# Sums of squares of the differential heads as two rounded matmuls, at other places in TensorE's order

## The edit

The square is stored twice, once as float32 and once rounded to fp32r; VectorE subtracts the two, and the sum over 64 elements is two fp32r matmuls, of the rounded square and of the remainder. The query's sum stands between part 1 and part 2 of the key's product instead of ahead of it; the key's sum stands behind the fourth transposing and part 1 of the value's product instead of ahead of both. On VectorE the third head block's mixing comes ahead of the weight remainder `split(u + 2)`, on ScalarE the fourth copy ahead of the rounding `hi(u + 3)`. The constant table has one more 128x128 block.

```diff
-EXACT = ["ident", "neg_from", ..., "pick"]
+EXACT = ["ident", "neg_from", ..., "pick", "pairs64"]
...
                 def qk_square(n, j):
                     act.wait_ge(evac, n.of(3, v0 + j + 1 + CREDIT))
                     act.activation(q_sq[:, :], q_raw[j][:, :], ACT.Square).then_inc(df_sq, 1)
+                    act.activation(q_sq_hi[:, :], q_raw[j][:, :], ACT.Square).then_inc(df_sq, 1)
...
                     keep_turned(n, 2)
                     if not last:
                         qk_square(n + 1, 1)
+                    keep_turned(n, 3)
+                    if not last:
                         hi(u + 3)
-                    keep_turned(n, 3)
-                    if not last:
                         qk_scale(n + 1, 1)
...
+                def qk_square_rest(n, j):
+
+                    dve.wait_ge(df_sq, n.of(4, 2 * j + 2))
+                    dve.tensor_tensor(q_sq_lo[:, :], q_sq[:, :], q_sq_hi[:, :].bitcast(f32), ALU.subtract).then_inc(df_sqlo, 1)
...
                     maxima(n, 2)
                     if not last:
+                        qk_square_rest(n + 1, 0)
                         qk_turn(n + 1, 0)
                     maxima(n, 3)
+                    mix(n, 2)
                     if not last:
                         split(u + 2)
-                    mix(n, 2)
                     mix(n, 3)
                     if not last:
                         qk_scaled(n + 1, 0)
                         qkv_tile(n + 1, 1)
                         qk_parts(n + 1, 1)
+                        qk_square_rest(n + 1, 1)
                         qk_turn(n + 1, 1)
                         split(u + 3)
...
                 qk_parts(At(0), 0, False)
+                qk_square_rest(At(0), 0)
                 qk_turn(At(0), 0)
                 qk_scaled(At(0), 0)
                 qkv_tile(At(0), 1)
                 qk_parts(At(0), 1)
+                qk_square_rest(At(0), 1)
                 qk_turn(At(0), 1)
...
                 def qk_sum(n, j, ahead=True):
 
-                    pe.wait_ge(df_sq, n.of(2, j + 1))
                     if j and ahead:
                         pe.wait_ge(df_p, n.of(8, -2))
-                    pe.matmul((ob, S[0])[j][:, :], table("ones64"), q_sq[:, :], start=True, stop=True).then_inc(df_sum, 1)
+                    pe.wait_ge(df_sq, n.of(4, 2 * j + 2))
+                    pe.matmul((ob, S[0])[j][:, :], table_r("pairs64"), q_sq_hi[:, :], start=True, stop=False)
+                    pe.wait_ge(df_sqlo, n.of(2, j + 1))
+                    pe.matmul((ob, S[0])[j][:, :], table_r("pairs64"), q_sq_lo[:, :], start=False, stop=True).then_inc(df_sum, 1)
...
                         pe.wait_ge(df_o, n.of(3, 1))
+                        linear(n + 1, 1, (0, 1))
                         qk_sum(n + 1, 0)
-                        linear(n + 1, 1)
+                        linear(n + 1, 1, (2,))
                     else:
                         begin_out(1, 1, (0, 1))
                     turn_diff(n, 2)
                     if not last:
                         linear(n + 1, 2, (0,))
+                    turn_diff(n, 3)
+                    if not last:
+                        linear(n + 1, 2, (1,))
                         qk_sum(n + 1, 1)
-                    turn_diff(n, 3)
-                    if not last:
-                        linear(n + 1, 2, (1,))
                     weigh(n, last)
```

More of the change, by code:

```diff
@@ L34 @@
 TABLES = ["ident", "ones", "ones64"]
-EXACT = ["ident", "neg_from", "neg_before", "hide_sb", "hide_diff", "hide_causal", "keep_ssd", "pick"]
+EXACT = ["ident", "neg_from", "neg_before", "hide_sb", "hide_diff", "hide_causal", "keep_ssd", "pick", "pairs64"]
 T_RC = len(TABLES) * P
@@ L65, in shape_tables @@
         "ones64": k // 64 == q // 64,
+        "pairs64": k // 64 == q // 64,
     }
@@ L247, in three_blocks @@
         o_sq, o_rs, o_n = (new(f"o_{k}", [P, SEQ]) for k in ("sq", "rs", "n"))
+        q_sq_hi, q_sq_lo = new("q_sq_hi", [P, SEQ], f32r), new("q_sq_lo", [P, SEQ], f32r)
         new = place(0)
@@ L359, in three_blocks @@
         df_sq, df_sum, df_rs, df_gain, df_qk = sem("df_sq"), sem("df_sum"), sem("df_rs"), sem("df_gain"), sem("df_qk")
+        df_sqlo = sem("df_sqlo")
         df_osq, df_osum, df_ors, df_o = sem("df_osq"), sem("df_osum"), sem("df_ors"), sem("df_o")
@@ L646, in head @@
                         qk_square(n + 1, 1)
-                        hi(u + 3)
                     keep_turned(n, 3)
                     if not last:
+                        hi(u + 3)
                         qk_scale(n + 1, 1)
@@ L1823, in head @@
                         linear(n + 1, 2, (0,))
-                        qk_sum(n + 1, 1)
                     turn_diff(n, 3)
@@ L1827, in head @@
                         linear(n + 1, 2, (1,))
+                        qk_sum(n + 1, 1)
                     weigh(n, last)
```

## What the kernel has to compute

```python
def rms_norm(x, g):
    xf = x.astype(jnp.float32)
    y = xf * lax.rsqrt(jnp.mean(xf * xf, axis=-1, keepdims=True) + EPS)
    return (y * g.astype(jnp.float32)).astype(x.dtype)

def diff_mixer(h, positions, w_in, w_out, q_g, k_g, ..., sub_g, layer_idx):
    q, k, v = jnp.split(jnp.einsum('bsd,de->bse', h, w_in), 3, axis=-1)
    q = rms_norm(q.reshape(b, s, DIFF_HEADS, 2, DIFF_HEAD_DIM), q_g)
    k = rms_norm(k.reshape(b, s, DIFF_HEADS, 2, DIFF_HEAD_DIM), k_g)
    q1 = partial_rope(q[..., 0, :], positions)
    ...
    o = differential_attention(q1, q2, k1, k2, v, lam)
    o = rms_norm(o.reshape(b, s, DIFF_HEADS, DIFF_V_DIM), sub_g) * (1.0 - lam_init)
    return jnp.einsum('bse,ed->bsd', o.reshape(b, s, DIFF_HEADS * DIFF_V_DIM), w_out)
```

## Baseline

| | before |
|---|---|
| timed, median of 3 | 2266.86 us |
| profiled execution's own time | 2269.47 us |
| its span | 2267.7 us |
| TensorE matmul busy | 2208.1 us (97%) |
| VectorE busy | 1388.4 us (61%) |
| ScalarE busy | 799.1 us (35%) |
| TensorE's share of the chain that ended last | 84% |
| mean granted clock of TensorE | 0.992 |

### Profiler output for the unedited kernel

One profiled execution on the slowest core, in us unless ns is written; L12 is line 12 of the kernel. 1 busy time (PEld: TensorE's weight loads), 2 busy tenths in 40 slices (PEclk: granted clock), 3 DMA queues, 4 the chain that ended last, 5 costly groups with the idle time before them and its releaser, 6 DMA issues.

```text
span 2267.7 us, 28496 instructions
## 1 busy us (share of the span) xinstructions
PE 2208.1 (97%) x10128; PEld 1746.0 (77%) x10128; DVE 1388.4 (61%) x2096; ACT 799.1 (35%) x1166; POOL 0.2 (0%) x4
## 2 busy tenths in 40 slices
PE   7999999999999999899999999999999999999998
PEld 5777688888886666688888877777788888888886
DVE  5666565555447777654554466587865557888743
ACT  4444432222224555322222223447732323222222
POOL 0000000000000000000000000000000000000000
PEclk9999999999999999999999999999999999999999
DMA  4111133333332111233333332222233332333332
GB/s 130 47 55 56 38 98 97 92 96 96 93 104 62 50 55 56 65 93 100 94 93 97 94 82 73 57 67 64 66 98 99 97 96 86 102 95 99 94 97 88
DMA packets 368642, 188.29 MB, mean 83 GB/s; under 512 B 8968, under 2 KB 368313, under 8 KB 368569
## 3 DMA queue, kind: packets, MB, share of 16 engines
q1 hardware_dynamic: 368569, 187.30, 28.8%
HBM read 185.18 MB, written 2.10 MB: 83 GB/s over the span
## 4 chain that ended last, share of the span: by engine, by line
PE 84%; DVE 9%; ACT 4%; issue 3%; DVEq 0%; ACTq 0%
PE lin L1634 75%; PE S L1658 1%; DVE dmax L1007 1%; PE ob L1689 1%; PE S L1671 1%; ACT w_hi L521 1%; PE ob L1783 1%; DVE conv L1293 1%; PE S L1676 1%; PE S L1661 1%; PE S L1899 1%; DVE prob L1020 0%; ACT L772 0%; DVE w_lo L892 0%; PE ob L1927 0%
## 5 line engine op out<-in xcount | busy, mean ns | idle before, releaser
L521 ACT ACTIVATE w_hi<-raw 128x1024 fp32r<-128x1024 f32 x361 | 381.3, 1056 | 823.0 <-PE lin L1634 811.3
L892 DVE TENSOR_TENSOR w_lo<-raw,w_hi 128x1024 fp32r<-128x1024 f32 x361 | 440.9, 1222 | 203.6 <-ACT w_hi L521 202.8
L1634 PE MATMUL lin<-h_hi,w_hi 128*128 128x512 f32 x1928 | 496.3, 399 | 3.4 <-DVE exact L1524 2.8
L1634 PE MATMUL lin<-h_lo,w_hi 128*128 128x512 f32 x1928 | 480.7, 391 | 0.0
L1634 PE MATMUL lin<-h_hi,w_lo 128*128 128x512 f32 x1928 | 478.2, 390 | 0.0
L1634 PEld LDWEIGHTS lin<-h_hi,w_hi 128*128 128x128 f32 x1928 | 359.9, 189 | 91.5 <-issue 13.3
L1634 PEld LDWEIGHTS lin<-h_hi,w_lo 128*128 128x128 f32 x1928 | 361.0, 188 | 74.7 <-issue 0.5
L1634 PEld LDWEIGHTS lin<-h_lo,w_hi 128*128 128x128 f32 x1928 | 359.0, 188 | 73.7 <-issue 0.5
L1634 PE MATMUL lin<-gu_hi,w_lo 128*128 128x512 f32 x528 | 131.4, 389 | 0.0
L1634 PE MATMUL lin<-gu_lo,w_hi 128*128 128x512 f32 x528 | 131.4, 389 | 0.0
L1634 PE MATMUL lin<-gu_hi,w_hi 128*128 128x512 f32 x528 | 131.4, 389 | 0.0
(11 more groups left out here) (320 smaller groups left out, 2218.4 us busy)
## 6 DMA issues: line engine op xcount, KB each, us to landing
raw<-in_w_in_dram SPq DMA_DIRECT2D x108, 512.0 KB, 3.8
raw<-in_w_gate_dram SPq DMA_DIRECT2D x44, 512.0 KB, 3.8
raw<-in_w_up_dram SPq DMA_DIRECT2D x44, 512.0 KB, 3.8
raw<-in_ffn_up_dram SPq DMA_DIRECT2D x44, 512.0 KB, 3.8
raw<-in_w_down_dram SPq DMA_DIRECT2D x32, 512.0 KB, 3.8
raw<-in_w_out_dram SPq DMA_DIRECT2D x24, 512.0 KB, 3.8
raw<-in_ffn_down_dram SPq DMA_DIRECT2D x16, 512.0 KB, 3.9
raw<-in_w_down_dram SPq DMA_DIRECT2D x16, 384.0 KB, 3.3
```

What stands on the lines that cost most here:

```text
L521: act.activation(w_hi[u.slot][:, :, :], raw[u.slot][:, :, :], ACT.Copy).then_inc(hi_ready, 1)
L892: dve.tensor_tensor(w_lo[u.slot][:, :, :], raw[u.slot][:, :, :], w_hi[u.slot][:, :, :].bitcast(f32), ALU.subtract).then_inc(lo_ready, 1)
L1634: ins = pe.matmul(acc, (wh, wh, wl)[part][:, k, :], (hi, lo, hi)[part][:, k0 + k, :], start=first and part == 0 and k == 0, stop=last and ...
```

## Measured

Change in run time: -0.27%.

| | before | after |
|---|---|---|
| median of 11 timed runs | 2266.82 us | 2259.78 us |
| lowest and highest | 2261.16, 2269.59 | 2256.04, 2264.18 |
| profiled execution's span | 2267.7 us | 2258.8 us |
| TensorE, VectorE, ScalarE busy | 2208.1, 1388.4, 799.1 us | 2204.3, 1397.0, 806.8 us |

The ratio is 0.9973 (95% interval 0.9964 to 0.9982), 4.1 to 8.2 us faster, around a difference of 7.0 us in the medians. The page after the change has TensorE's matmuls 3.8 us less busy (span, then busy times; the last line is the chain that ended last).

A forecast was written before the change was run, and what follows sets the result against it. TensorE was taken to set the time in the head loop, with VectorE deciding after the change. Terms: -6.1 us in seven heads, +1.4 ahead of the loop, +0.1 for the copy, -4.6 us, so 2262.3 us, within 2259.8 to 2265.5.

The forecast's parts named there:

- A float32 sum costs 1.0 us of TensorE and two rounded matmuls 0.46 us: On TensorE in the head loop: replacing the float32 matmul by two rounded ones saves 0.54 us a sum.
- In a head the key's remainder decides: In each loop head: key's remainder ends at 750.9, TensorE waits about a microsecond, weighting starts 0.9 us earlier; seven heads give 6.1 us.
- Ahead of the loop 1.4 us are lost: Before the loop nothing hides the remainders: the key's sum ends at 697.8 against 696.45, giving back 1.4 us.
- The longer constant copy costs perhaps 0.1 us: At the kernel's start: the longer constant copy adds perhaps 0.1 us.
- The slower outcome: Before the key's sum: second square and remainders come 2.0 us late against 1.0 saved, seven heads, about 2275 us; slower's chance 0.07.
- a saving of 0.54 us for each sum: On TensorE: a float32 sum's 1.0 us replaced by two rounded matmuls of 0.46 us together.
- 0.69 us of VectorE for each remainder: On VectorE: each remainder is new work of 0.69 us, priced by like operations there.

## Looking back

### Why the prediction was right, and what it left out

The main cause of the gain is the order of the work, and the rounding works against it. With the new places alone and float32 sums the kernel was 12.0 us faster than before (2252.44 against 2264.40 us, ratio 0.9942); with the rounding alone it was 12.1 us slower (2276.53 against 2264.40, ratio 1.0055). Together they gave the measured 7.0 us (2266.82 to 2259.78, interval 4.1 to 8.2). The two do not simply add up: on top of the new places the rounding cost about 5 us (12.0 less 7.0), and on the old ones 12.1 us. With the old places TensorE waited 1.50 us in a head for the query's remainder; with the new ones two parts of the key's product stand in front, and it did not wait for it at all.

The prediction was 2262.3 us, 4.6 us faster, in a range of 2259.8 to 2265.5; the measured median is 2259.78, at its lower edge. That it is not outside is chance in part; the stages below show about 5 us of gain, close to the forecast. Point by point:

- *A float32 sum costs 1.0 us of TensorE and two rounded matmuls 0.46 us.* About so. In the trace the rounded pair of the query takes 0.47 us (738.55 to 739.02). The float32 sum took 1.00 us in its old place and 0.88 us in the new one with the places alone (737.08 to 739.79, less 1.83 us for the product part behind it). "FP8 and Floating Point Precision" in the Trainium skill, section "TensorE Precision Notes", says that true float32 takes four passes through the array; here 0.88 us over the 0.23 us of one rounded matmul is 3.8, so the trace agrees.
- *In a head the key's remainder decides, TensorE waits for it about as long as before for the square, and the weighting starts 0.9 us earlier.* The stretch from the last scores to the weighting went from 13.85 to 12.88 us, 0.97 us less, and the six heads from 28.80 to 27.87 us each. The size held, the make-up did not: the single wait of about a microsecond that was forecast measured 0.36 us at the remainder, as TensorE had already waited 0.25 us for VectorE at the third transposing and 0.45 us at the fourth. Together that is 1.06 us. Before, the waits were 1.12 us for the key's square and 0.49 us at the third transposing, and the forecast left the second out.
- *Ahead of the loop 1.4 us are lost.* 1.61 us in the trace (16.38 to 17.99 us); with the first head's two sums in float32 the stage took 16.43 us. The forecast's own times give 1.3 us and not 1.4, as 695.47 plus 1.0 is 696.47. It counted the loss at the key's sum; in the trace the longest wait, 1.09 us, is at the query's remainder, and the key's sum waits 0.37 and 0.26 us.
- *The longer constant copy costs perhaps 0.1 us.* The copy took 754 ns against 685 before, 0.07 us more.
- *The slower outcome: the second square and both remainders pile up in front of the key's sum, 1.0 us a head lost.* It did not come in the change, where TensorE waited 0.36 us at the key's sum. With the rounding in the old order a head lost 1.4 us, but mostly at another place: TensorE waited 1.50 us for the query's remainder at the query's sum, and 1.53 us at the key's, where before it had waited 1.12.

The terms for the stages, with the clock at full rate, sum to about 4.9 us: 5.57 in six heads, 0.98 in the first (22.27 to 21.29 us, the latter from the run with the first sums in float32, where the clock did not fall), less 1.61. The interval of 4.1 to 8.2 us holds that sum. The other 2 us of the 7.0 in the medians can't be assigned: executions of one kernel differ by 8 us, and in the two later sets of runs the kernel before had medians of 2264.40 and 2264.88 us, 2 us below the 2266.82 of this comparison. The two profiled spans differ by 8.9 us, of which only 3.5 lie in the changed stages.

What the prediction left out is a price for each of the two parts. It named a saving of 0.54 us for each sum and 0.69 us of VectorE for each remainder, and then followed VectorE to the key's sum for both parts at once. It never asked what the new places gain with the sums left in float32, which turned out to be the faster kernel. The runs show the account. From places alone to the change, a stretch between last scores and weighting grows by 0.91 us (11.97 to 12.88):

| step on TensorE | places alone | the change | difference |
|---|---|---|---|
| query's sum | 0.88 | 0.47 | -0.41 |
| part 2 of the key's product to the third transposing | 1.83 | 2.27 | +0.44 |
| part 0 of the value's product to the fourth | 2.04 | 2.54 | +0.50 |
| key's sum to the weighting | 0.86 | 1.18 | +0.32 |

The rest, 0.06 us, is spread over the other steps. In the trace of the change VectorE waits for no engine from the query's tile to the key's remainder, so each 0.69 us put into it moves the mixings, and then the key's tile, squares and remainder. With the remainder left out of the changed kernel (one rounded matmul, one square, the low part dropped) a head took 26.30 us against 27.87: the remainders with their second squares cost 1.57 us a head, 0.46 of it TensorE's own. That head is also faster than the 26.93 us with the new places and float32 sums, so a cheaper matmul does gain; what VectorE adds for the remainders takes more than that away. Half a microsecond a head also comes from VectorE's third mixing ahead of the weight remainder: with only that order put back, and float32 sums, a head grew from 26.93 to 27.46 us.

### What to carry to other kernels

Before making an operation cheaper on the engine that sets the time, look whether the larger cost is a wait in front of the operation, and try the operation at another place first: that alone gained 12.0 us here and left TensorE busy 161.00 of 161.59 us over six heads. Before splitting an operand into a high and a low part, look whether the engine that makes the remainder has slack in that very stretch. Its busy share does not tell: VectorE was busy 79% of the time over the six heads before (135.65 of 172.78 us), and yet the remainders put on it cost more than the cheaper matmuls gained. Take a change apart into its parts and price each, even when they came as one.

### What the runs showed of the hardware

The granted clock after short waits. In the changed kernel and with the rounding alone TensorE waited 1.09, 0.35 to 0.37 and 0.26 us for the first sums, beside 0.79 and 1.1 us that all kernels have there; both then ran the first head at a mean clock of 0.93. In the changed kernel the granted clock was 0.50, which is 1.2 GHz, from 697.5 to 700.5 us, and the head took 22.87 us against 21.29 with the first sums in float32. In none of the five profiles without those three waits did it fall there. But in the eighth head, after a wait of 1.83 us for VectorE that looks the same in every trace, four profiles (before, after, the rounding alone, the change without the remainder) show 0.93 and 23.6 to 23.7 us, and three (both kernels with the places, and the first sums in float32) show 1.00 and 22.1 us. So the same wait does not always bring the fall, and two out of two is no proof. "TensorE: Matmul & The Clock Gate" in the Trainium skill, "Part 1: The HAM clock gate", says that the clock has two rates alone, and that how long a kernel runs at the lower one at its start varies from run to run with the phase of the monitor that sets the clock. The stretches at 0.50 and at 1.00 in these traces agree with the first. The second could be why the same wait brings the fall in four profiles and not in three, but no run here shows the phase.

For the reading of traces this means that a difference of 8.9 us between two spans can be more clock than change: 5.7 us of it had come about before the first instruction of the changed stages.
